# Norm weight loads on the scalar queue, the second tile's pieces and unit 2's routing at earlier gathers, and the last sums in smaller parts

## The diff under test

The four small loads (norm gains, gate bias) are issued by ScalarE instead of SyncE. The pieces `wB` of tile B's output projection stand one gather earlier, ten buffers are used from gather 34 on instead of 40, the second half of unit 1's search takes 8 gathers instead of 13, unit 2's search starts at gather 38 instead of 43, and query projections are split over two gathers. Tile B's last half is summed and normed as two quarters, each with a PSUM bank of its own; at the end the square-root table is loaded before the squares, and two of the four stores are issued by ScalarE.

```diff
-SUM_BANK = {C: 4, A: 6, B: 4}
+SUM_AT = {C: ((4, 0),) * 4, A: ((6, 0), (6, 256), (7, 0), (7, 256)), B: ((4, 0), (4, 256), (5, 0), (6, 0))}
-EARLY, WIDER = 16, 40
+EARLY, WIDER = 16, 34
 HALF_ROUTE = (((0, 1, 2, 3), (4, 5, 6, 7), (8, 9, 10, 11), (12,)),
-              tuple((step,) for step in range(13)))
-ROUTE_FROM = (22, 30, 43)
+              ((0, 1), (2, 3), (4, 5), (6, 7), (8, 9), (10,), (11,), (12,)))
+ROUTE_FROM = (22, 30, 38)
-FINALS = [(C, (0,)), (A, (0, 1, 2, 3)), (B, (0, 1)), (B, (2, 3))]
-FULL_AT = [GROUPS, 5 * GROUPS, NQ - 16, NQ]
+FINALS = [(C, (0,)), (A, (0, 1, 2, 3)), (B, (0, 1)), (B, (2,)), (B, (3,))]
+FULL_AT = [GROUPS, 5 * GROUPS, NQ - 16, NQ - 8, NQ]
-         ("pq1", "a", 20, 21, 3), ("ps1", "a", 21, 21, 7), ("la1", "v", 25, 25, 2), ("lb1", "v", 42, 42, 5)]
-for _i, _b in enumerate((6, 7, 6, 7)):
-    WORK += [(f"wB{_i}", "v", 24 + 2 * _i, 25 + 2 * _i, _b)]
-WORK += [("hB0", "a", 57, 57, 5), ("hB1", "a", 58, 58, 4), ("pq2", "a", 33, 34, 5), ("ps2", "a", 37, 38, 5),
+         ("pq1", "a", 20, 21, 3), ("ps1", "a", 21, 21, 7), ("la1", "v", 25, 25, 2), ("lb1", "v", 37, 37, 5)]
+for _i, _b in enumerate((6, 5, 6, 7)):
+    WORK += [(f"wB{_i}", "v", 23 + 2 * _i, (25, 27, 29, 31)[_i], _b)]
+WORK += [("hB0", "a", 57, 57, 5), ("hB1", "a", 58, 58, 4), ("pq2", "a", 33, 34, 5), ("ps2", "a", 35, 36, 5),
...
-        WORK += [(f"pq{_n}", "a", _q - 8, _q - 7, 5 if _q < 160 else 7), (f"ps{_n}", "a", _q - 4, _q - 3, 4 if _q < 160 else 6)]
+        WORK += [(f"pq{_n}", "a", _q - 6, _q - 5, 5 if _q < 160 else 7), (f"ps{_n}", "a", _q - 4, _q - 3, 4 if _q < 160 else 7)]
...
-    return (last - 1, last) if job[0] == "w" else (last,)
+    return (last - 1, last) if job[0] == "w" or job[:2] == "pq" else (last,)
...
         @block.sync
-            for dst, src in ((gvec[0:8, :], g_mix[0].rearrange("(k p) -> k p", p=P)),
...
-                sp.dma_start(dst, src).then_inc(gains_landed, 16)
             sp.dma_start(x[:, A, :], x_prompt[0, 0:128, :]).then_inc(x_in[A], 16)
...
-                for c in range(4):
+                for c in range(4 if i < len(FINALS) - 1 else 2):
...
         @block.scalar
+            for dst, src in ((gvec[0:8, :], g_mix[0].rearrange("(k p) -> k p", p=P)),
...
+                act.dma_start(dst, src).then_inc(gains_landed, 16)
...
-                if i == len(FINALS) - 1:
-                    load_sqrt()
...
-            final_squares(3)
-            final_root(3)
+            load_sqrt()
+            final_squares(4)
+            final_root(4)
+            act.wait_ge(y_ready, len(FINALS))
+            for c in range(2, 4):
+                cols, lanes = slice(256 * c, 256 * c + 256), slice(32 * c, 32 * c + 32)
+                act.dma_start(y_prompt[0, 224:256, cols], xq[B][lanes, 3, :]).then_inc(y_out[len(FINALS) - 1], 16)
```

More of the change, by code:

```diff
@@ L242 @@
     if _n > 2:
-        WORK += [(f"pq{_n}", "a", _q - 8, _q - 7, 5 if _q < 160 else 7), (f"ps{_n}", "a", _q - 4, _q - 3, 4 if _q < 160 else 6)]
+        WORK += [(f"pq{_n}", "a", _q - 6, _q - 5, 5 if _q < 160 else 7), (f"ps{_n}", "a", _q - 4, _q - 3, 4 if _q < 160 else 7)]
     WORK += [(f"list{_n}", "v", _l, _l + 1, 5 if _l < 156 else 7)]
-WORK += [(f"fq{_i}", "a", FULL_AT[_i] + 4, FULL_AT[_i] + 5, 6) for _i in range(1, 3)] + [("fq3", "a", NQ, NQ, 6)]
+WORK += [(f"fq{_i}", "a", FULL_AT[_i] + 4, FULL_AT[_i] + 5, 7) for _i in range(1, 4)] + [("fq4", "a", NQ, NQ, 7)]
 WORK.sort(key=lambda w: w[2])
@@ L502, in _ @@
         def _(sp):
-            for dst, src in ((gvec[0:8, :], g_mix[0].rearrange("(k p) -> k p", p=P)),
-                             (gvec[8:16, :], g_ffn[0].rearrange("(k p) -> k p", p=P)),
-                             (gvec[16:18, :], b_gate[0].rearrange("(k p) -> k p", p=P)), (gvec[18:19, :], g_gla)):
-                sp.dma_start(dst, src).then_inc(gains_landed, 16)
             sp.dma_start(x[:, A, :], x_prompt[0, 0:128, :]).then_inc(x_in[A], 16)
@@ L1016, in spread_half, with head_queries @@
                 return ins
-            def head_queries(bank, n):
+            def head_queries(bank, n, hh):
                 t, h0 = TILE_OF[n], 2 * ((n - 1) % 4)
@@ L1026, in head_queries @@
                     work_need(pe, "tA3")
[L1027 to L1031, removed]
+                c0 = (h0 + hh) % 4 * P
+                for k in range(KT):
+                    ins = pe.matmul(bank[:, hh * P:hh * P + P], w[:, k, c0:c0 + P], hT[:, k, COL[t]:COL[t] + P],
+                                    start=(k == 0), stop=(k == KT - 1))
                 return ins
@@ L1096, in combine @@
                 part = 0 if t == C else g // 4
-                opens = TILE_OF.index(t) == u and w == 0 and g % (16 if t == C else 8) == 0
+                opens = TILE_OF.index(t) == u and w == 0 and g in {C: (0,), A: (0, 8), B: (0, 8, 12)}[t]
                 if q == 32:
@@ L1103, in combine @@
                 pe.wait_ge(uv_landed[s], 16 * USES[q])
-                bank, c0 = SUM_BANK[t] + part // 2, part % 2 * 256
+                bank, c0 = SUM_AT[t][part]
                 for c in range(4):
@@ L1160, in work @@
                 elif job.startswith("pq"):
-                    ins = head_queries(out, n)
+                    ins = head_queries(out, n, part)
                 elif job.startswith("ps"):
@@ L1189, in _ @@
                     work(job, part)
-            work("fq3", 0)
+            work("fq4", 0)
         @block.scalar
@@ L1206, in rms @@
                 return act.activation(out, mean_square, ACT.Sqrt, bias=eps[0:out.shape[0], :])
+            for dst, src in ((gvec[0:8, :], g_mix[0].rearrange("(k p) -> k p", p=P)),
+                             (gvec[8:16, :], g_ffn[0].rearrange("(k p) -> k p", p=P)),
+                             (gvec[16:18, :], b_gate[0].rearrange("(k p) -> k p", p=P)), (gvec[18:19, :], g_gla)):
+                act.dma_start(dst, src).then_inc(gains_landed, 16)
             def load_sqrt():
@@ L2046, in add_sums @@
                 if t == C:
-                    out, sums = xqc[:, :], ps[:, SUM_BANK[t], 0:256]
+                    out, sums = xqc[:, :], ps[:, SUM_AT[t][0][0], 0:256]
+                elif n == 1:
+                    out, sums = h2[:, t, 256 * p0:256 * p0 + 256], ps[:, SUM_AT[t][p0][0], 0:256]
                 elif n == 2:
-                    out, sums = h2[:, t, 256 * p0:256 * p0 + 512], ps[:, SUM_BANK[t] + p0 // 2, :]
+                    out, sums = h2[:, t, 256 * p0:256 * p0 + 512], ps[:, SUM_AT[t][p0][0], :]
                 else:
-                    out, sums = h2[:, t, :].rearrange("p (a b) -> p a b", a=2), ps[:, SUM_BANK[t]:SUM_BANK[t] + 2, :]
+                    out, sums = h2[:, t, :].rearrange("p (a b) -> p a b", a=2), ps[:, SUM_AT[t][0][0]:SUM_AT[t][0][0] + 2, :]
                 dve.tensor_tensor(out, out, sums, ALU.add).then_inc(acc_read, 1)
@@ L2096, in _ @@
                     final_rows(FULL_AT.index(q - 6))
-            add_sums(3)
-            final_rows(3)
+            add_sums(4)
+            final_rows(4)
 _INS = ["x_prompt", "x_sample", "cache_k_window", "cache_v_window", "state_gla", "meta_tokens", "g_norm_mix", "w_in",
```

## What the kernel has to compute

```python
h = rms_norm(x, g_norm_mix)          # then mixers, gates, output projection, residual
x = x + merge_branches(...)
h = rms_norm(x, g_norm_ffn)
q = (h @ w_q).reshape(T, 8, 2, 64)
s = einsum('thcd,hcnd->thcn', q, sub_keys)          # 128 keys per half
sv, si = top_k(s, 16)
cand = sv[:, :, 0, :, None] + sv[:, :, 1, None, :]  # 16 x 16 candidates
fv, fpos = top_k(cand, 16)
eidx = take_along_axis(cidx, fpos)                  # 16 experts per token and head
w = softmax(fv)
act = gelu(einsum('thkd,td->thk', u[eidx], h))
x = x + einsum('thk,thkd->td', w * act, v[eidx])
y = rms_norm(x, g_norm_final)
```

## The kernel as it stood

| | us |
|---|---|
| median of 3 executions | 979.88 (978.13 to 982.60) |
| the profiled execution's own time | 982.51 |
| its span in the trace | 980.7 |
| busy: TensorE / VectorE / ScalarE / GpSimd | 737.1 / 591.6 / 381.3 / 297.1 |
| share of the chain that ended last: gathers under way / TensorE / issue | 48% / 29% / 7% |
| first issue of a small gain load on SyncE | 0.75 |
| first gather issued | 227.1 |

### Its profile

One profiled execution on the slowest core, in us unless ns is written; L12 is line 12 of the kernel. 1 busy time (PEld: TensorE's weight loads), 2 busy tenths in 40 slices (PEclk: granted clock), 3 DMA queues, 4 the chain that ended last, 5 costly groups with the idle time before them and its releaser, 6 DMA issues.

```text
span 980.7 us, 13788 instructions
## 1 busy us (share of the span) xinstructions
PE 737.1 (75%) x4616; PEld 378.8 (39%) x4616; DVE 591.6 (60%) x1470; ACT 381.3 (39%) x1172; POOL 297.1 (30%) x317
## 2 busy tenths in 40 slices
PE   6999989989897877866856666666765766766664
PEld 5777767577564523312412212212311311211121
DVE  2122453474657788678487767777766766755453
ACT  2141532232235454446644334335334334333343
POOL 3100010203232443343253434333333333333320
PEclk9999999999998978665685755855855855555555
DMA  9932229638999999899999999999999999999993
GB/s 325 302 112 87 86 89 301 249 121 321 407 417 341 339 424 426 337 426 426 411 419 426 427 426 426 425 427 423 427 426 425 426 427 426 426 427 427 426 426 136
DMA packets 67613, 347.46 MB, mean 354 GB/s; under 512 B 8868, under 2 KB 14087, under 8 KB 30663
## 3 DMA queue, kind: packets, MB, share of 16 engines
q0 software_dynamic: 42352, 306.16, 75.4%
q1 hardware_dynamic: 25190, 40.42, 12.1%
HBM read 344.03 MB, written 3.54 MB: 354 GB/s over the span
## 4 chain that ended last, share of the span: by engine, by line
DMA 48%; PE 29%; issue 7%; DVE 7%; ACT 6%; POOL 1%; DVEq 0%; SPq 0%; POOLq 0%; ACTq 0%
DMA uv<-in_peer_uv,idx 48%; PE ps L680 10%; PE ps L1106 4%; DVE uv L2000 2%; PE ps L1118 2%; PE ps L1030 1%; PE ps L672 1%; ACT acts L1419 1%; ACT wz L1422 1%; PE ps L771 1%; POOL uv L641 1%; ACT h L1457 1%; ACT acts L1411 1%; PE ps L1083 1%; PE ps L790 1%
## 5 line engine op out<-in xcount | busy, mean ns | idle before, releaser
L2000 DVE CUSTOM_DVE_ANT_0 uv<-ps,uv 128x1024 f32<-128x1024 f32 x288 | 350.4, 1223 | 204.8 <-DMA uv<-in_peer_uv,idx 182.8
L1106 PE MATMUL ps<-uv,wz 128*32 128x256 f32 x2304 | 266.4, 549 | 205.4 <-ACT wz L1422 204.6
L641 POOL DMA_INDIRECT uv<-in_peer_uv,idx x288 | 274.5, 953 | 474.4 <-PE ps L1106 385.6
L1411 ACT ACTIVATE acts<-dots 128x1 f32<-128x1 f32 x288 | 58.2, 202 | 384.5 <-DVE dots L2000 381.7
L1106 PEld LDWEIGHTS ps<-uv,wz 128*32 128x32 f32 x2304 | 53.8, 129 | 385.5 <-ACT wz L1422 368.0
L680 PE MATMUL ps<-hT,ring 128*128 128x256 f32 (+2 forms) x512 | 123.0, 399 | 0.0
L680 PEld LDWEIGHTS ps<-hT,ring 128*128 128x128 f32 x512 | 96.3, 190 | 22.4 <-issue 1.0
L1422 ACT ACTIVATE wz<-cst,acts 128x32 f32<-128x32 f32 x288 | 92.5, 321 | 9.4
L1419 ACT ACTIVATE acts<-acts,wT 128x1 f32<-128x1 f32 x288 | 84.8, 295 | 9.3
L1083 PE MATMUL ps<-hla,e 128*128 128x512 f32 x160 | 77.3, 574 | 9.7 <-DVE dots L2000 8.2
L1083 PE MATMUL ps<-hlb,e 128*128 128x512 f32 x128 | 72.2, 662 | 0.0
(11 more groups left out here) (340 smaller groups left out, 739.2 us busy)
## 6 DMA issues: line engine op xcount, KB each, us to landing
ring<-in_w_in SPq DMA_DIRECT2D x8, 2048.0 KB, 8.7
uv<-in_peer_uv,idx POOLq DMA_INDIRECT x288, 20.2
ring<-in_w_out SPq DMA_DIRECT2D x2, 2048.0 KB, 8.3
tslot<-in_w_out SPq DMA_DIRECT2D x2, 2048.0 KB, 19.0
tslot<-in_w_branch_a SPq DMA_DIRECT2D x2, 1024.0 KB, 10.4
tslot<-in_w_branch_b SPq DMA_DIRECT2D x1, 2048.0 KB, 17.3
tslot<-in_w_peer_q SPq DMA_DIRECT2D x1, 2048.0 KB, 8.4
ring<-in_w_peer_q SPq DMA_DIRECT2D x1, 2048.0 KB, 10.2
```

Of the source, the lines that this page charges most:

```text
L641: pool.indirect_dma_start(uv[s][:, :], None, peer_uv, bass.IndirectOffsetOnAxis(ap=idx[:, u, at:at + 1], axis=0)).then_inc(uv_landed[s], 16)
L1106: ins = pe.matmul(ps[32 * c:32 * c + 32, bank, c0:c0 + 256], wz[q % NS], uv[s][:, D + 256 * c:D + 256 * c + 256], start=opens, stop=True, ...
L1411: act.activation(acts[:, 0, s:s + 1], dots[:, s:s + 1], ACT.Gelu).then_inc(gelu_done, 1)
L2000: dve.tensor_tensor_reduce(u, rows, u, 1.0, 0.0, ALU.mult, ALU.add, dots[:, s:s + 1]).then_inc(dotted, 1)
```

## Forecast, written ahead of the run

The prediction took transfers to bound the kernel from first gather to last (288 gathers of 1 MB at 426 to 428 GB/s). It summed 979.9 - 5 (middle) - 1.2 (start) - 2.4 (end) = 971.3 us, range 967 to 976.5.

## On the chip

Run time went down by 0.52%.

The changed kernel takes 976.19 us in the median of 10 executions (973.51 to 979.16). The kernel before, run beside it, takes 981.6 (978.13 to 983.44). The ratio is 0.9948, with a 95% interval from 0.9934 to 0.9962: 5.4 us faster, where 8.6 were forecast, from 979.9 to 971.3. The profiled execution has a span of 974.2 us.

The account below looks back on a forecast made before the run.

Parts of the forecast that it names:

- four terms: Whole kernel: hole ahead of gather 64 4 us, ten buffers about 2 us, start 1.2 us, end 2.4 us.
- the two settings of the middle: Between gathers: earlier search for unit 2 and earlier ten buffers, taken as 5 us together, not 6, because of VectorE.
- The hole ahead of gather 64: Stretch 400 to 410 us: starting unit 2's list five gathers earlier and splitting the query projection gains 4 us.
- The other outcome that the forecast named: Gathers 22 to 52: VectorE and TensorE run behind, new 14 us hole ahead of gather 64, 985 us; slower 0.04.
- Ten buffers from gather 34: Stretch 330 to 340 us, with six buffers in use: ten from gather 34 on return about 2 us.
- Lateness of TensorE: Follow-up's rival, 320 to 330 us: TensorE and VectorE late whatever the buffers; hole stays below 280 GB/s; no chance given.
- The start: Before the first gather: x load leaves SyncE sooner, no longer behind four small loads, gaining 1.2 us.
- The end: After the last addition: half as many columns, table loaded earlier and two queues for the stores save 2.4 us.

## Afterwards

### Why the prediction was partly wrong

The forecast was 971.3 us, 8.6 below the kernel before; the gain was 5.4 us. The direction was right. Of its four terms two were right, one had the wrong sign and one came to nothing that shows. The time misses the forecast by 4.9 us: 3.2 us of gain are missing, and the kernel before measured 981.6 us beside the changed one, not the 979.9 that the sum started from. It still lies in the stated range of 967 to 976.5 us because that range was wide, not because the terms held.

**Main cause of the measured time.** Two parts of the change gain and one gives part of it back. Starting unit 2's search (the search for the expert numbers of the gathers from 64 on) five gathers earlier is worth 0.40 to 0.48%, about 4 to 4.7 us: with only that start put back the kernel took 980.2 us instead of 976.2, and GpSimd again stood 19.3 us waiting for the list ahead of gather 64. The shorter end is worth 2.6 us: alone on the old kernel it brought 978.3 us beside 981.0. The switch to ten buffers at gather 34 costs 0.25 to 0.33%, about 2.5 to 3.6 us: with it put back to gather 40 alone the kernel took 972.6 us, and with the search put back as well 977.4 instead of 980.2. Each of the two sizes of the switch is barely clear of noise by itself (about 0.2 to 0.3% either way), but both have the same sign, and the trace shows the wait. The ratios make a chain: with both settings put back the kernel stands at 0.9963 of the old one, the early switch alone raises it to 0.9988, and the early search then brings it to 0.9948. The free check is that 0.9963 is also the shorter end alone (0.9967). So of the 5 us forecast for the two settings of the middle together, 0.15% was left, about 1.5 us.

**The hole ahead of gather 64, forecast at 4 us of gain from an earlier search: right.** The stretch from 400 to 410 us went from 224 to 426 GB/s, and the run that put the later start back measured 4.0 us. The other outcome that the forecast named, a new hole there and 985 us, did not come. That the denser search would cost VectorE something was allowed for with 1 us, on a reading that it was 75 to 100% busy between gathers 28 and 57; in the kernel before it was 59% busy from 320 to 330 us and 76 to 100% in the other stretches from 300 to 370. VectorE does run at 9.96 of 10 us from 350 to 360 in the changed kernel, but the transfers stay at 423 GB/s there, with ten buffers in use.

**Ten buffers from gather 34, forecast at about 2 us of gain: the step that failed.** The forecast read the early switch as four more buffers and looked only at the stretch where six had been too few. It didn't ask what the first new buffer waits for. The new buffers lie on operands of tile B's output projection, and the wait for its last piece stands at the switch, ahead of every later gather, as GpSimd issues in order. In the changed kernel gather 34 stood 5.94 us for that piece and went out at 327.18 us, although combine 28 had freed an old buffer at 321.95. With the switch at gather 40 the same gather went out at 321.37. The stretch from 320 to 330 us moved 211 GB/s with the early switch and 398 without. Lateness of TensorE was the rival: TensorE's granted clock averages 0.66 in the 10 us before, between its two levels of 1.2 and 2.4 GHz, and half a piece of the projection takes 3.76 us there instead of 1.97. Two runs cross the switch with the clock. With the early switch and unit 2's search put back, that clock was 1.00, and gather 34 stood 5.94 us all the same; 320 to 330 moved 228 GB/s. With the late switch and the search put back, that clock was 0.67, and gather 34 stood 1.55 us; 320 to 330 moved 382 GB/s. So the switch, not the clock, makes this hole and costs the 3 us. The hole before it, from 310 to 320, stands in all eight profiles: 206 and 220 GB/s where the clock averages 0.67 and 0.66, 252 to 294 where it is 1.00, with either switch. The clock may have a part in that one; its cause stays open.

**The start, forecast at 1.2 us: nothing that shows.** The forecast followed the chain that ended last and shortened its first link, the load of x behind four small loads. It didn't ask what else the next engine needs. With the four small loads on ScalarE's queue, x lands about 1.2 us earlier, but the gains and the identity matrix, which GpSimd loads in both kernels, now land behind 1 MB of x: the 64 KB of the identity matrix take 5.5 us instead of 2.3, and in three of the five profiles with the loads on ScalarE it is this matrix that comes last. TensorE's matmul, which needs both, moves from 3.8 to 7.5 us; VectorE copies its result before it scales tile A's rows; and the transposes that wait for these rows move from 8.3 to 9.0 (8.2 to 9.2 in the five profiles, 8.0 to 8.5 in three with the loads on SyncE). With the loads back on SyncE the kernel took 975.7 us, not slower than 976.2. The third gather leaves at 225.7 to 227.1 us in the five and at 226.3 to 227.2 in the three, so half a microsecond of gain is not excluded. Whether it is the other queue or the earlier x that delays the small loads was not tested. The Trainium skill says in "DMA: Bandwidth & Descriptors", section "Issuing engines are not separate DMA queues", that transfers started by different engines run on the same 16 transfer engines and interleave, so that issuing from several saves only the issuing time. The trace agrees on both sides: what is saved at the start is issuing time (x leaves 1.37 us earlier), and at the end it takes 0.86 us to issue two stores on each of two queues instead of 1.75 for four on one.

**The end, forecast at 2.4 us: right.** From the last dot product to the end of the span it takes 8.7 us instead of 11.4. The table load (1.28 us) now runs beside the last combine, the add works on 256 columns (0.42 us instead of 0.69), and the extra quarter costs the loop nothing that the profiles show (742.6 us from the third gather to the last dot product instead of 742.3, with the end alone changed). The Trainium skill gives about 1283 ns for such a load in "ScalarE: Activation LUTs", section "What ACT_TABLE_LOAD costs"; the traces show 1.28 us.

**The rest.** Tile B's pieces one gather earlier, the denser second half of unit 1's search and the split query projection were run only together: with the switch and unit 2's search put back, the kernel stood at 0.9963 (0.9949 to 0.9977) of the old one, and the shorter end alone at 0.9967. They are worth nothing that these runs can show; that some of them gain and others lose is not excluded.

### What to carry to other kernels

A larger pool of buffers is worth what its first new buffer allows: before an in-order queue switches to new memory, look up what still reads that memory, and place the switch behind the end of that work, so that the old buffers go on being filled until then. When a chain's first transfer is to start sooner, list everything that the next engine needs, small transfers too, and keep these ahead of the large ones, as the loads on SyncE did here. And when several changes go in together, undo each alone on the chip: here one of them hid about a third of the gain of the others.

### What had not been expected of the hardware

The same code starts the loop at different times: in eight profiles that differ ahead of the loop only in the queue of the small loads, the third gather leaves between 225.7 and 227.2 us, and the five with the loads on ScalarE alone span 1.4 us. Part of the spread arises by 17 us: the 16 recorded matmuls of the first projection tile take 3.67 to 4.66 us in the eight chains of waits. And a small transfer that is issued beside large ones lands late: 9.5 KB of gains on a queue of their own took 5.32 us from the last issue to landing, while the two 512 KB halves of x, issued 1.26 and 0.78 us before it, took 3.7 and 5.0.
